# Final tiles 1 and 5: scale and bias on GpSimd, in four pieces of 256 columns each

## The diff under test

For tiles 1 and 5, the last step leaves VectorE. GpSimd does it in place as two operations (multiply by the inverse root, add the bias) on pieces of 256 columns. A tile's four pieces follow GpSimd's small operations for tiles p+2 to p+5. ScalarE stores tiles 1 and 5 in its steps 7 and 11 instead of 4 and 8. A new semaphore counts the pieces, and the loads of tile 11 now share the semaphore of tiles 9 and 10.

```diff
--- before.py
+++ after.py
@@ -46,7 +46,7 @@
 FAR = 1e30
 ROUND = float(3 * 2 ** 22 * P)
 F_SLOTS = 10
-Y_GROUP = (0, 1, 2, 3, 3, 4, 4, 5, 5, 6, 6, 7)
+Y_GROUP = (0, 1, 2, 3, 3, 4, 4, 5, 5, 6, 6, 6)
 F_BANKS = 4
 ADA_N = 256
 CB = 2 * KD
@@ -69,6 +69,7 @@
 N_LATE = len(POINTS)
 Z_AT = (1, 0, 2, 3, 4, 5)
 PE_TILES = (NT - 4, NT - 3)
+POOL_TILES = (1, 5)
 N_DIAG = 8
 N_EARLY = 5
 
@@ -405,7 +406,7 @@
 
             " idx_ready xe_made gu_done dn_done silu_made act_made ae_made gain_made y_ready y_idx"
 
-            " last_loaded y_summed f_taken f_stats f_rstd_made f_gained f_ready f_diag f_summed f_copied f_stored"
+            " last_loaded y_summed f_taken f_stats f_rstd_made f_gained f_ready f_diag f_pooled f_summed f_copied f_stored"
             " dve_steps pool_steps dve_carrier pool_carrier"
         ).split()}
         ada_loaded = [sem(f"ada_loaded{s}") for s in range(ADA0_SLOTS)]
@@ -674,7 +675,7 @@
             for t in range(NT - 2, NT):
                 q = 0 if t < SEQ_TILES[0][1] else 1
                 for b in range(2 if t == NT - 1 else 1):
-                    sp.wait_ge(S["f_ready"], t - len(PE_TILES) + 1 + b)
+                    sp.wait_ge(S["f_ready"], t - len(PE_TILES + POOL_TILES) + 1 + b)
                     c = slice(512 * b, 512 * (b + 1)) if t == NT - 1 else slice(0, D)
                     sp.dma_start(y_out[q][bass.ds((t - SEQ_TILES[q][0]) * P, P), c], fin[t][:, c]).then_inc(S["f_stored"], 16)
             sp.wait_ge(S["f_stored"], 16 * (NT + 1))
@@ -818,6 +819,13 @@
                 else:
                     pool.wait_ge(S["f_stats"], 2 * NT + 1)
                 nc.gpsimd.tensor_tensor(f_rstd[:, t:t + 1], f_varr[:, t:t + 1], half_neg[:], ALU.pow).then_inc(S["f_rstd_made"], 1)
+                for p in POOL_TILES:
+                    if p + 2 <= t < p + 6:
+                        pool.wait_ge(S["f_gained"], p + 1)
+                        c = slice(DQ * (t - p - 2), DQ * (t - p - 1))
+                        st.done(nc.gpsimd.tensor_scalar(fin[p][:, c], fin[p][:, c], f_rstd[:, p:p + 1], None, ALU.mult))
+                        st.sync()
+                        nc.gpsimd.tensor_tensor(fin[p][:, c], fin[p][:, c], ln2_b[:, c], ALU.add).then_inc(S["f_pooled"], 1)
 
         @block.scalar
         def _(act):
@@ -1070,9 +1078,12 @@
                 nc.scalar.activation(f_mean[:, t:t + 1], f_sum[:, t:t + 1], ACT.Copy, scale=-1.0 / D).then_inc(S["f_stats"], 1)
                 act.wait_ge(S["f_stats"], 2 * t + 1)
                 nc.scalar.activation(squares[:], fin[t][:], ACT.Square, bias=f_mean[:, t:t + 1], accum_out=f_sqsum[:, t:t + 1]).then_inc(S["f_stats"], 1)
-                if t >= 3 and t - 3 not in PE_TILES:
-                    act.wait_ge(S["f_ready"], t - 2)
+                if t >= 3 and t - 3 not in PE_TILES + POOL_TILES:
+                    act.wait_ge(S["f_ready"], t - 2 - sum(p < t - 3 for p in POOL_TILES))
                     f_store(t - 3)
+                if t - 6 in POOL_TILES:
+                    act.wait_ge(S["f_pooled"], NQ * (POOL_TILES.index(t - 6) + 1))
+                    f_store(t - 6)
                 if t - 1 in PE_TILES:
                     act.wait_ge(S["f_rstd_made"], t)
                     nc.scalar.activation(diag_r[:, PE_TILES.index(t - 1), :], ident[:], ACT.Copy, scale=f_rstd[:, t - 1:t]).then_inc(S["f_diag"], 1)
@@ -1587,7 +1598,7 @@
                 f_residual(t)
                 if t >= 1:
                     f_gain(t - 1)
-                if t >= 2 and t - 2 not in PE_TILES:
+                if t >= 2 and t - 2 not in PE_TILES + POOL_TILES:
                     f_scale(t - 2)
             dve.wait_ge(S["f_stats"], 2 * NT)
             nv.tensor_scalar(f_varr[:, NT - 1:NT], f_sqsum[:, NT - 1:NT], 1.0 / D, EPS, ALU.mult, ALU.add).then_inc(S["f_stats"], 1)
```

## The program it belongs to

```python
y = hierarchical_moe(h.reshape(bsz * s, d), ...)      # top-2 experts per token, summed
return layer_norm(ALPHA * x + g2 * y, ln2_g, ln2_b)

def layer_norm(x, g, b):
    mu = mean(x); xc = x - mu; var = mean(xc * xc)
    return xc * rsqrt(var + LN_EPS) * g + b
```

## The kernel as it stood

| what | value |
|---|---|
| median of the timed runs | 1141.16 us |
| profiled execution, its own time | 1140.59 us |
| span of its profile | 1138.8 us |
| mean granted TensorE clock | 0.994 |
| busy in the span: PE, DVE, ACT, POOL | 98%, 50%, 16%, 32% |
| bytes moved, slices of the page around the first half of the last stage | 413 to 416 GB/s |

### Profiler output for the unedited kernel

The page is one execution under the profiler, slowest core; times in us unless marked ns, Lnnn a source line. Parts: engine busy times, 40 slices in busy tenths (PEclk is TensorE's granted clock), DMA queues, the critical chain, the costliest instruction groups (busy, mean ns, idle before and its releaser), DMA issues.

```text
span 1138.8 us, 37082 instructions
## 1 busy us (share of the span) xinstructions
PE 1112.6 (98%) x15204; PEld 802.0 (70%) x15205; DVE 572.4 (50%) x1475; ACT 178.0 (16%) x373; POOL 363.5 (32%) x574
## 2 busy tenths in 40 slices
PE   8999999999999999899999999999999999999998
PEld 7889999998878777666666666666666666666653
DVE  3555355457899999733333333333333333333268
ACT  3331111123122222210000000000000000000234
POOL 0043331001000001044444444444444444444423
PEclk9999999999999999899999999999999999999999
DMA  9964231015522356999999778999979999399996
GB/s 309 331 184 149 78 111 38 19 53 157 178 97 112 110 184 253 406 391 413 411 375 413 318 277 317 413 416 411 413 284 415 408 414 416 120 372 412 377 393 271
DMA packets 105348, 319.41 MB, mean 280 GB/s; under 512 B 14476, under 2 KB 46364, under 8 KB 88903
## 3 DMA queue, kind: packets, MB, share of 16 engines
q1 hardware_dynamic: 91366, 288.08, 65.9%
q0 software_dynamic: 12480, 25.23, 6.1%
q10 hardware_dynamic: 1440, 5.24, 1.1%
HBM read 289.63 MB, written 33.61 MB: 284 GB/s over the span
## 4 chain that ended last, share of the span: by engine, by line
PE 79%; DVE 12%; DMA 2%; issue 2%; SPq 2%; ACT 1%; DVEq 0%; POOL 0%; POOLq 0%; PEldq 0%
PE banks L1967 34%; PE banks L1977 17%; PE banks L1623 4%; PE banks L1625 4%; PE banks L1624 4%; PE banks L1610 2%; PE banks L1612 2%; PE banks L1611 2%; DVE h L1328 2%; PE banks L2028 2%; PE banks L2029 2%; PE banks L1606 1%; DVE h L1331 1%; DMA sh2b<-mod_rows 1%; PE banks L1670 1%
## 5 line engine op out<-in xcount | busy, mean ns | idle before, releaser
L1967 PE MATMUL banks<-gu,xT 128*32 128x256 f32 x7168 | 408.1, 379 | 5.6 <-issue 4.1
L1967 PEld LDWEIGHTS banks<-gu,xT 128*32 128x32 f32 x7168 | 242.2, 110 | 152.4 <-issue 9.3
L1977 PE MATMUL banks<-dn,aT 128*32 128x256 f32 x3584 | 214.6, 379 | 1.4 <-DVE aT L1510 1.4
L1977 PEld LDWEIGHTS banks<-dn,aT 128*32 128x32 f32 x3584 | 121.7, 110 | 73.3 <-DVE aT L1510 1.8
L1502 DVE STREAM_TRANSPOSE xT<-xg 128x256 f32<-128x256 f32 x113 | 50.3, 445 | 240.3 <-PE banks L1967 240.3
L764 POOL DMA_INDIRECT xg<-h_rows,g_idx x116 | 128.0, 1103 | 120.8 <-POOL g_idx L761 96.4
L776 POOL DMA_INDIRECT y_rows<-y_sb,s_idx x112 | 114.7, 1024 | 112.8 <-POOL s_idx L772 99.8
L1022 ACT ACTIVATE act_s<-banks 128x128 f32<-128x128 f32 x112 | 31.1, 278 | 551.1 <-PE banks L1967 551.1
L1623 PE MATMUL banks<-hT_h,win_h 128*128 128x256 f32 x384 | 110.0, 286 | 2.0 <-ACT z2T L888 1.1
L1624 PE MATMUL banks<-hT_l,win_h 128*128 128x256 f32 x384 | 107.2, 279 | 0.0
L1625 PE MATMUL banks<-hT_h,win_l 128*128 128x256 f32 x384 | 107.2, 279 | 0.0
(11 more groups left out here) (287 smaller groups left out, 1310.2 us busy)
## 6 DMA issues: line engine op xcount, KB each, us to landing
gu<-in_w_gate_up SPq DMA_DIRECT2D x128, 1024.0 KB, 13.8
dn<-in_w_down SPq DMA_DIRECT2D x64, 1024.0 KB, 16.9
y<-y_rows SPq DMA_DIRECT2D x24, 512.0 KB, 12.7
ada_raw<-in_w_ada SPq DMA_DIRECT2D x20, 512.0 KB, 8.0
ada_raw<-in_w_ada SPq DMA_DIRECT2D x10, 1024.0 KB, 6.0
win_raw<-in_w_in SPq DMA_DIRECT2D x8, 768.0 KB, 8.9
h_rows<-h SPq DMA_DIRECT2D x12, 512.0 KB, 2.6
fin<-x_rows SPq DMA_DIRECT2D x12, 512.0 KB
```

Source lines behind the costliest of these rows:

```text
L1967: last = mm(ps[2][g * RB:(g + 1) * RB, 0:2 * HQ], xT[:, k * RB:(k + 1) * RB], cols[:, g], start=k == 0, stop=k == KD - 1)
L1977: last = mm(ps[3][g * RB:(g + 1) * RB, 0:DQ], aT[:, k * RB:(k + 1) * RB], dn[s][:, k, g * DQ:(g + 1) * DQ], start=k == 0, stop=k == KE - 1)
```

## On the chip

About level: a run takes 0.35% more time than it did.

The kernel with the change took 1145.39 us (median of 8 runs, 1142.15 to 1147.48), the kernel before, beside it, 1140.86 us (8 runs, 1139.71 to 1142.52). The ratio is 1.0035, with a 95% interval of 1.0025 to 1.0045: by it some 4.0 us slower (1140.86 x 0.0035; 2.9 to 5.1 us; the two medians lie 4.5 us apart). The profiled execution took 1145.12 us, its span 1143.4 us.

The account below looks back on a forecast made before the run. The prediction took TensorE to bound the last stage. Its sum was 1141.16 + 0.9 (TensorE's wait before tile 9) + 0.3 (pieces on GpSimd) = 1142.4 us, with a range of 1141.0 to 1144.2 us.

Parts of the forecast that it names:

- VectorE's relief brings almost nothing: In the last stage, two VectorE steps of 1.28 us fewer bring almost nothing: about 2.5 us turns into waiting for TensorE.
- The shared semaphore makes TensorE wait 0.9 us before tile 9: Before tile 9's matmuls, TensorE waits about 2.1 us for tile 11's loads; tile 1's moved store returns 1.2; left 0.9 us.
- The pieces cost 0.3 us: In the last stage, eight GpSimd pieces may push VectorE back by up to 5 us, mostly covered; 0.3 us added.
- The two engines hinder each other: In the last stage, GpSimd and VectorE hinder each other in SBUF, read from a one-column GpSimd operation of 0.85 us.

## Afterwards

### Why the prediction was wrong

The forecast was 1142.4 us, 1.2 us slower, most likely within 0.2%; measured were some 4.0 us. Of the 1.2 us, 0.9 stood for a wait of TensorE at tile 9 and 0.3 for the pieces on GpSimd. The first was 0 to 0.3 us in the profiles in which tile 1's store had moved too, and cost no measurable time; the second was the cause. So the direction came out right in the main by luck.

**Main cause.** The last pieces of tile 5 stand on GpSimd just before the inverse roots of tiles 10 and 11, and these are on the path that sets the end. With the change, the time from the start of the matmul behind tile 11's last on TensorE to the end of the span grew from 11.03 to 13.76 us. With tile 11's loads on a semaphore of their own and all the pieces it was 13.74 us and the kernel 1.003 times as long as before; with the pieces of the last two steps left out of that kernel it was 11.25 us, and the kernel was as long as before (0.9997, 0.9984 to 1.001).

In the trace the 2.7 us are made up so, counted from that matmul. VectorE's scale of tile 10 starts 0.9 us later than before (3.92 against 3.03 us), because the inverse root of tile 10 is late. The scale of tile 11 starts 2.0 us later (7.55 against 5.55), because a longer gain and the inverse root of tile 11 come on top. The last 0.7 us arise between that scale and the end. There, tile 5's store waited for its last piece and held back those of tiles 8 and 9, so that three stores (issued at 1135.61, 1137.11 and 1138.61) went out beside the last three of SyncE. No run changes these stores alone, but one profile speaks for them: with tile 5 alone on GpSimd the scale of tile 11 came when it did before (5.56 us), the same three stores were held back (1134.55, 1136.05 and 1138.14), and from that scale to the end it took 6.0 us, against 5.5 before, 6.2 with the change, and 5.4 to 5.5 in the four kernels in which tile 5's store didn't wait for the last pieces or the pieces were short.

**VectorE's relief brings almost nothing: right in its result, not in its way.** The prediction read that tile 11's residual waited 0.21 us for TensorE, so that two scales of 1.28 us fewer on VectorE would turn into waiting. The residual did wait. But what was freed didn't turn into waiting: gains and scales took 27.0 us in all, against 26.9 before, since those that met a piece took longer. (Of the two steps that VectorE leaves out for tiles 8 and 9, which the prediction gave as the reason for that wait, only tile 8's lies before this residual; the sum doesn't depend on it.)

**The shared semaphore makes TensorE wait 0.9 us before tile 9: wrong in size.** The prediction had the last loads land 2.1 us after tile 9 was due, and gave back 1.2 us for tile 1's store, which moves behind them. In the trace of the change tile 9's matmuls came at TensorE's pace; the loads landed just as its first weight load was due, so nothing was to spare. With everything but the pieces, and with the additions left out, tile 9 came 0.27 and 0.25 us late for its loads, and both kernels took as long as before (1.0004); the pieces with a semaphore of tile 11's own still cost 1.003. The mechanism exists: with tile 5 alone moved to GpSimd, and tile 1's store left where it was, TensorE waited 1.98 us there, near the 2.1 us that the prediction worked out for that case. Counted from tile 0's first matmul, 33.0 us had been worked out for the last landing without the moved store (1119.4 - 1086.4). With it the loads were in after 31.2 us in the trace of the change (1118.81 - 1087.66), and tile 9 started after 31.2 and 32.4 us in the two profiles in which it came late: 0.6 to 1.8 us earlier, with the forecast 1.2 in between. And in the trace of the change tile 9 was due 0.6 us later than before, since TensorE had waited at tile 3.

**The pieces cost 0.3 us: this is the step that failed, in size and in place.** The prediction gave each operation on 256 columns an estimated 0.3 to 0.4 us, without a row for such an operation. No row of the kernel before shows one; the nearest on GpSimd were a select over 128 columns (0.29 us) and an iota over 384 (0.44 us). (Sixteen operations at that price are 4.8 to 6.4 us, not the "up to 5 us" of its text.) Measured were 1.20 us for a multiplication and 1.19 us for an addition on average, 19.1 us in all; 0.93 and 0.72 us at the shortest. A step on GpSimd, from the variance of one tile to that of the next, took 4.00 us in steps 4 to 6 (it starts at 1108.88, 1112.88, 1116.89 and 1120.89 us) and 3.75 us in steps 7 and 8, against 3.43 us for a tile on TensorE, so GpSimd couldn't keep up: the variance of tile 10 (1131.76 us) began 1.4 us after ScalarE had its sum ready (1130.38). And the prediction set the sum of the eight pieces against VectorE's freed time and TensorE's wait over the whole stage, where what counts is who waits for GpSimd in the last two steps. The 0.3 us it added for this was not worked out from anything; the pieces measured 2.7 us at the end of the stage. With the additions left out, GpSimd kept up, the time from the matmul behind tile 11's last to the end was 10.98 us, and the kernel took as long as before (1.0004).

**The two engines hinder each other: right, and dearer than thought.** The prediction read this from a one-column operation of GpSimd that took 0.85 us and ended only as the next residual began. It did end so, at 1118.39 us, and beside a residual the same operation took 0.19 us (at 1128.14 us). The residual that follows is

```profile
1118.25 1.21 DVE L1575 SCALAR_TENSOR_TENSOR fin<-fin,banks 128x1024 f32<-128x1024 f32 x1
```

With the pieces, an addition that meets a gain waits for its end, and then the scale that follows on VectorE takes longer. The timeline of the kernel after shows it in VectorE's step 4:

```profile
1106.93 1.28 DVE L1590 SCALAR_TENSOR_TENSOR fin<-fin,f_mean,ln_gb 128x1024 f32<-128x1024 f32 x1
1107.01 1.79 POOL L828 TENSOR_TENSOR fin<-fin,ln_bb 128x256 f32<-128x256 f32 x1
1108.13 1.75 DVE L1595 SCALAR_TENSOR_TENSOR fin<-fin,f_rstd,ln_bb 128x1024 f32<-128x1024 f32 x1
```

The addition takes 1.79 us instead of 0.72, and the scale 1.75 instead of 1.28. A residual, which reads one of its operands from PSUM, stayed at 1.21 to 1.22 us throughout. The Trainium skill, "SBUF — State Buffer", section "Who interferes with whom", says that a VectorE instruction with two SBUF inputs contends with a GpSimd instruction that reads SBUF, and that whichever issues first holds the ports while the other blocks. These three lines agree with it (the gain came first and took 1.28 us; the addition behind it 1.79; the scale behind that 1.75). Not every line does: in the run with the additions left out, a multiplication was issued 0.37 us before a gain and overlapped it for 0.57 us by the recorded spans, and the gain still took 1.28 us.

**What stays open.** The trace gives 2.7 us at the end of the stage, the timed runs 2.9 to 5.1 us for the whole change and, worked out from the ratio, 2.3 to 4.7 us for the form with tile 11's own semaphore. The profiled execution was also 1.3 us later at tile 0's first matmul (1087.66 against 1086.40), and its matmuls took 0.6 us longer from there to the matmul behind tile 11's last (41.98 against 41.37), with a wait for loads at tile 3. Both appear in the profile of the kernel without the last two pieces as well (1089.29 us, then 42.26 us), whose time over all runs is that of the kernel before. Tile 3 came late by 0.3 us or more in the profile of every kernel with pieces and of none without, but three of them took as long as before (1.0004, 1.0004, 0.9997), so these are no sign of what the change costs. Whether a rest of about 1 us has another cause, the shared semaphore in some executions among them, wasn't settled.

### What to carry to other kernels

Before work is moved to an idle engine, look at what that engine already does on the path to the end: GpSimd was busy for 32% of the kernel before and idle for most of its last stage, but its one-column operations release VectorE, and whatever stands in front of them delays the end. Work out the engine's time per step with a measured row for the moved operation and compare it with the pace of the stage (here 3.7 to 4.0 us in most steps against 3.43); if it is over the pace, the backlog comes out in the last steps. Relief for an engine that already waits for another at the end brought nothing here, and between VectorE and GpSimd relief on one side can come back as longer operations on the same side.

### What the runs showed of the hardware that was not expected

- On GpSimd a multiplication of 256 columns by a one-column operand took 0.93 us at the shortest, longer than an addition of two 256-column operands (0.72 us). VectorE's fused multiply and add on 1024 columns took 1.28 us.
- A multiplication that begins during a residual left the gain beside it unchanged (1.28 us in the run with the multiplication alone). One that began during a gain took 1.63 us, and the following scale 1.49 us. One that began 0.12 us before a scale (1133.44 and 1133.56 in the kernel after) took 0.93 us, and the scale 1.44 us. So what a piece cost here depended on the VectorE operation during which it was issued.
